# Two slots instead of one between the three token groups of a head in the delta-rule stage

## What was changed

The three groups of a head stand 0, 2 and 4 slots behind the first instead of 0, 1 and 2. As the scan follows the last group, it moves two slots later against the first group, and the scaling of the keys, which may only overwrite `d_K` after the scan of the head before, moves from the step "zx5" to the step "cross1".

```diff
@@ -2454,8 +2454,8 @@
             return ublock(ps[HALVES[q], y_bank(g) + off, :], n)
         STAGES_OF_GROUP = ["g", "tca", "first"] + [x for k in range(1, NLEV) for x in (f"y{k}", f"zx{k}")] + ["cross1", "cross2", "w"]
         PER = len(STAGES_OF_GROUP)
-        LATER = (0, 1, 2)
-        Q_AT, K_AT = STAGES_OF_GROUP.index("y2"), STAGES_OF_GROUP.index("zx5")
+        LATER = (0, 2, 4)
+        Q_AT, K_AT = STAGES_OF_GROUP.index("y2"), STAGES_OF_GROUP.index("cross1")
         NST = NT
         NUP = NT - 1
```

## What the kernel has to compute

```python
kb = kc * bc[..., None]
t_mat = jnp.where(strict, jnp.einsum('bnhid,bnhjd->bnhij', kb, kc) * decay, 0.0)
rhs = jnp.concatenate([vc * bc[..., None], kb * jnp.exp(gc)[..., None]], axis=-1)
sol = lax.linalg.triangular_solve(jnp.eye(CHUNK, dtype=F32) + t_mat, rhs, left_side=True, lower=True)
u, w = sol[..., :dv], sol[..., dv:]
att = jnp.einsum('bnhid,bnhjd->bnhij', qc, kc) * decay
...
def step(s, inp):
    u_n, w_n, att_n, qd_n, kd_n, gl_n = inp
    v_new = u_n - jnp.einsum('bhcd,bhdv->bhcv', w_n, s)
    o_n = jnp.einsum('bhcd,bhdv->bhcv', qd_n, s) + jnp.einsum('bhij,bhjv->bhiv', att_n, v_new)
    s = s * jnp.exp(gl_n)[..., None, None] + jnp.einsum('bhcd,bhcv->bhdv', kd_n, v_new)
    return s, o_n
```

## The kernel as it stood

| | |
|---|---|
| time, median of 3 | 1958.54 us (1958.21 to 1967.2) |
| profiled execution | 1959.11 us, its span 1957.1 us |
| busy over the span | PE 1734.9 us (89%), DVE 898.4 (46%), ACT 739.0 (38%), POOL 327.8 (17%) |
| busy from 1560 to 1850 us (290 us) | PE 245.36, DVE 178.92, ACT 136.52, POOL 76.15 |

### Its profile

How to read it: one execution, slowest core, us unless ns; L and a number is a source line. 1 busy time by engine, 2 the same in 40 slices (tenths; PEclk the granted TensorE clock), 3 DMA queues, 4 the chain that set the end, 5 groups by cost and what they waited for, 6 DMA issues and landing times.

```text
span 1957.1 us, 31591 instructions
## 1 busy us (share of the span) xinstructions
PE 1734.9 (89%) x13068; PEld 1175.9 (60%) x13068; DVE 898.4 (46%) x1653; ACT 739.0 (38%) x1558; POOL 327.8 (17%) x325
## 2 busy tenths in 40 slices
PE   2996999889899998899997899998999879988898
PEld 1663444334455554477565665468887768888686
DVE  1577555301122235533465553146667355765532
ACT  2452444440122222422353455145556344454421
POOL 0000567670000000000000344000000043221000
PEclk8997899989899999999998899999999999998899
DMA  8102000002200026244302000312222331224032
GB/s 331 48 3 89 1 1 1 1 36 91 72 1 1 1 90 209 81 151 151 112 22 78 1 1 1 122 59 69 81 92 85 132 99 57 87 72 133 4 124 94
DMA packets 68604, 140.98 MB, mean 72 GB/s; under 512 B 6165, under 2 KB 32089, under 8 KB 68334
## 3 DMA queue, kind: packets, MB, share of 16 engines
q1 hardware_dynamic: 47342, 80.05, 12.0%
q0 software_dynamic: 8640, 33.75, 5.0%
q10 hardware_dynamic: 12480, 25.17, 3.6%
HBM read 107.71 MB, written 31.17 MB: 71 GB/s over the span
## 4 chain that ended last, share of the span: by engine, by line
PE 70%; DVE 8%; ACT 6%; issue 6%; DMA 3%; POOL 2%; DVEq 1%; POOLq 1%; ACTq 1%; PEld 1%; SPq 0%; PEldq 0%
PE ps L1082 7%; PE ps L558 7%; PE ps L1505 3%; PE ps L1144 3%; PE ps L569 3%; PE ps L1531 3%; PE ps L1337 3%; PE ps L1339 3%; PE ps L1338 3%; PE ps L942 3%; PE ps L904 3%; PE ps L927 2%; DVE work L973 2%; POOL work L878 2%; PE ps L928 2%
## 5 line engine op out<-in xcount | busy, mean ns | idle before, releaser
L878 POOL TENSOR_TENSOR work<-gg,work 128x512 f32<-128x512 f32 (+3 forms) x208 | 227.2, 1112 | 209.9 <-ACT gg L1041 170.2
L973 DVE TENSOR_REDUCE work<-ps 128x1 f32<-128x512 f32 (+2 forms) x272 | 145.1, 562 | 121.2 <-PE ps L904 119.3
L1041 ACT ACTIVATE gg<-ps 128x512 f32<-128x512 f32 (+3 forms) x256 | 128.6, 517 | 145.8 <-PE ps L928 86.5
L1082 PE MATMUL ps<-hT,wring 128*128 128x512 f32 (+1 forms) x384 | 132.6, 506 | 4.3 <-DVEq L186 4.3
L558 PE MATMUL ps<-wring,hT 128*128 128x512 f32 x288 | 131.2, 610 | 3.3 <-ACT hT L431 3.3
L904 PE MATMUL ps<-kA,qA 128*128 128x128 f32 (+3 forms) x336 | 114.7, 379 | 17.0 <-DVE window_r L961 5.8
L1337 PE MATMUL ps<-hT_r,f_yh 128*128 128x512 f32 x288 | 117.3, 407 | 6.2 <-DVE wring_r L1402 6.2
L942 PE MATMUL ps<-gg,work 128*64 128x512 f32 (+3 forms) x512 | 120.1, 549 | 0.9 <-ACT gg L1041 0.9
L927 PE MATMUL ps<-qA,kA 128*128 128x512 f32 (+3 forms) x256 | 108.6, 424 | 13.1 <-ACT gg L1041 9.9
L1339 PE MATMUL ps<-hT_r,f_yl 128*128 128x512 f32 x288 | 115.3, 400 | 0.0
L1082 PEld LDWEIGHTS ps<-hT,wring 128*128 128x128 f32 x384 | 65.0, 197 | 71.9 <-issue 65.0
(11 more groups left out here) (410 smaller groups left out, 3670.6 us busy)
## 6 DMA issues: line engine op xcount, KB each, us to landing
work<-in_w_mod ACTq DMA_DIRECT2D x10, 2048.0 KB, 13.0
work<-in_x_sample SPq DMA_DIRECT2D x16, 512.0 KB, 6.7
wring<-in_w_in_even POOLq DMA_DIRECT2D x4, 2048.0 KB, 9.4
out_y_sample<-work SPq DMA_DIRECT2D x16, 512.0 KB, 3.1
work<-out_y_sample SPq DMA_DIRECT2D x16, 512.0 KB, 4.9
wring<-in_w_in_odd POOLq DMA_DIRECT2D x3, 2048.0 KB, 9.1
wring<-in_w_in_odd POOLq DMA_DIRECT2D x12, 512.0 KB, 6.9
yA_gated<-work SPq DMA_DIRECT2D x8, 576.0 KB, 2.8
```

The lines of the kernel that those rows point to most:

```text
L878: mm = pool.tensor_tensor(to, pT[2 * (i % 2) + j][:, 0:(qb - qa) * P], to, ALU.add)
L973: v.tensor_reduce(dst, src, AX.X, ALU.max).then_inc(sm("mx_used"), 1)
L1041: act.activation(pT[2 * (i % 2) + j][:, 0:n], ps[:, ST_BANKS[j], 0:n], ACT.Exp, scale=0.125).then_inc(sm("p_done"), 1)
L1082: mm = pe.matmul(ps[:, n % 2, 0:m], w[:, k, b * P:(b + 1) * P], hT[:, k, o:o + m], start=(k == 0), stop=(k == KD - 1))
```

## Expected

TensorE was taken to set the pace mid-head, with VectorE's chain ahead of it at handovers. Sum: 1958.5 + 4 (start) + 2 (end) + 0 (handovers) = 1964 us, range 1953 to 1975.

## Timing with the edit

The edit cost 0.57% of the run time.

The changed kernel takes 1969.86 us (median of 20 runs, 1963.08 to 1977.48), the kernel before 1957.69 us beside it. The ratio is 1.0057 with a 95% interval of 1.0046 to 1.0069, so about 11 us more.

The account below looks back on a forecast made before the run.

Parts of the forecast that it names:

- In the middle of a head: Mid-head, TensorE sets the pace; slot pairs hold the same matmuls, VectorE (11.02 of 20) and ScalarE have slack: nothing expected.
- At the handovers: Where one head hands over to the next: VectorE's work unchanged, burst spread, so 0, between -2 and +2 us at each of three.
- At the start: Pipeline filling: a second and part of a third group's wait for GpSimd show, about 4 us after the filler work.
- At the end: Pipeline draining: last group's correction and 1.60 us "w" matmuls stand alone for two slots, behind copies: about 2 us.
- the strongest way to a clearly slower end: At each handover: VectorE's setup, no longer covered by the scan, adds some 3 us, giving 1974 us; chance of slower 0.32.

## Afterwards

### Why the prediction was right on the direction and wrong on the cause

The prediction gave 1964 us as the likeliest time, in a range of 1953 to 1975 us, with most weight (0.56) on a change within 0.5%. The kernel took 1969.86 us, 0.57% more (interval 0.46 to 0.69%). It is in the range, on the side that was forecast, and about twice as far from the start as the sum of 5.5 us said. The cause is another: inside the scans TensorE now waits 11.8 us for steps on VectorE that the new order puts ahead of the scan's own. That the range held is in part luck: a loss of about 22 us and a gain of about 11, neither of them in the sum, left a difference near it.

**In the middle of a head the prediction expected nothing.** This step failed, and the main cause of the slowdown lies here. TensorE was full in mid-head before, and VectorE was busy 11.0 of 20 us; the prediction took the rest as slack. But the scan of a head is a loop through TensorE, ScalarE and VectorE, and VectorE works through its steps in the order of the slots. With the groups two slots apart, the y steps of all three groups fall into one slot, and the scaling of the queries (about 1.4 us each) in that slot stands between the y copies and the scan's own state update and output copy. The scaling of the beta keys and the last group's decays came under the scan in the same way. In the three scans that run under another head TensorE waited 11.8 us, where it had waited 0, and they took 120.2 us instead of 107.5. With these three helper steps moved by one slot and nothing else changed, the waits were 0 again and the scans took 108.1 us. Moving only the scaling of the queries brought the kernel from 1969.86 to 1961.22 us.

**At the handovers it counted 0, since VectorE's work is unchanged.** This failed too. Between the last step of one scan and the first of the next, the three handovers took 85.4 us before and 78.8 after. The prediction did not see that the later scan is itself worth something. With the groups one slot apart and only the scan and the key scaling moved, the kernel took 1948.26 us, 0.9943 of the kernel before; with the key scaling alone 1.0001. So the change is a gain of about 11 us and a loss of about 22 us in one: the spacing costs twice what the result shows. Of this loss 12.3 us lie in the three scans and 6.0 in the handovers, by one profiled execution each.

**At the start it counted about 4 us, for a second and part of a third wait for GpSimd.** The size was near, the mechanism right in part. The waits for GpSimd's first masks were 4.97 and 1.41 us before and 7.39, 2.05 and 2.06 us after, 5.1 us more. The second group's wait, hidden before, shows (2.05 us), and the third group's grew by 0.65; but 2.4 us are growth of the first wait, which was not foreseen. Other waits shrank, so all waits up to the first scan rose by 2.0 us and the stretch by 4.8. For the rest, the granted clock was 0.91 instead of 1.00 from 1580 to 1600 us; what that made of the 2.8 us was not isolated.

**At the end it counted about 2 us, for matmuls of the last group that stand alone.** Wrong in sign: the last handover was 28.4 us before and 22.1 after. With the groups one slot apart and the scan moved it was 20.0 us. That part of its matmuls now runs under the scan before follows from the slot order; it was not measured by itself. There are losses at the end, but of another kind: the same matmuls took longer, the last twelve of step "w" 2.68 us instead of 1.60, and the last scan 23.1 instead of 21.7.

**As the strongest way to a clearly slower end it named VectorE's setup, no longer covered by the scan.** VectorE was the right engine, but it was the cover that hurt: setup that moved under the scan delayed it.

What stays open: with all three helper steps moved, and so the scans' waits wholly removed, the kernel still took 1.0019 of the kernel before, and with the scaling of the queries and of the beta keys moved 1.0024, while the one with groups one slot apart took 0.9943. In the first of these runs the decays, one slot earlier, lengthened the handovers, to 84.7 us against 73.3 in the second; that move alone brought the kernel to 1.0082. In the second the profiled stage was in fact 4.7 us shorter than before the change, but began 4.6 us later, in work that was not edited; why is not known. Nor was it isolated how the later scan gains its 11 us: in the profiled stage, 9.7 us shorter, about 3.6 us are waits, and the rest goes with a higher granted clock in the three handovers (1.00, 1.00 and 0.91, against 0.88, 0.94 and 0.76 before).

### What to carry to other kernels

In a software pipeline, a busy share of 55% on a helper engine is no slack if a tight loop passes through that engine: read what stands ahead of the loop's small steps in that engine's queue, slot by slot. Where two kinds of step alternate, a spacing of an even number of slots lines up like steps of all groups, and a helper step that belongs to them comes on top of their burst, in front of the loop; moving one kind of helper step, of about 1.4 us each, by one slot was worth about 8.6 us. And when a change has two parts, time each by itself: here one was worth 11 us and the other hid it.

### What the hardware showed that was not expected

**A two-input VectorE step lengthens while GpSimd works.** The query scaling (128x768, both inputs in SBUF) took 1.25 us where a GpSimd step of 0.86 us had begun 0.43 us before it, 1.61 us where such a step had begun less than 0.1 us before it, and 0.95 us with no GpSimd step beside it (in the run with the queries moved). The beta keys' scaling, of the same shape, took 0.95 and 1.60 us. Before the change none of the 24 scalings in the stage began within 0.1 us behind a GpSimd step; after it nine do, and take 1.59 to 1.61 us. VectorE's groups in the kernel after (line, engine, instruction, tiles, shapes, count, busy and mean ns), then GpSimd beside two of them (the first row is two steps, the second of which begins at 1641.77 us):

```profile
L2783 DVE TENSOR_TENSOR work<-work 128x768 f32<-128x768 f32 x8 | 10.8, 1355 | 0.0
L2787 DVE TENSOR_TENSOR work<-work 128x768 f32<-128x768 f32 x6 | 8.4, 1397 | 0.0
```
```profile
1640.94 1.69 POOL L2848 TENSOR_TENSOR work<-work,con 128x384 f32<-128x384 f32 x2 [2.78 <-PE ps L2632]
...
1660.16 0.86 POOL L2848 TENSOR_TENSOR work<-work,con 128x384 f32<-128x384 f32 x1 [6.12 <-PE ps L2632]
1660.24 1.60 DVE L2783 TENSOR_TENSOR work<-work 128x768 f32<-128x768 f32 x1
```

The means of these groups were 949 and 1249 ns before. The step of 1.61 us that began at 1641.83 lay beside GpSimd until 1642.63, 0.80 us, and was 0.66 us longer than the shortest (1.61 - 0.95). The other way round it is GpSimd that is longer: a scaling of the beta keys at 1668.14 us kept its 0.95 us, and the GpSimd step that began 0.24 us behind it took 1.43 us instead of 0.86. The Trainium skill, page "SBUF — State Buffer", section "SBUF: two separate sides", says that a VectorE instruction with two SBUF inputs and a GpSimd instruction that reads SBUF exclude each other on a shared pair of ports; this trace agrees with that in that of two such steps the one that began later was longer, here by 0.57 and 0.66 us.

**A gap on TensorE may cost again in clock.** In the kernel before, TensorE stood still for 2.40 us ("issue") at 1661.5 us, and twelve matmuls soon after took 2.44 us; with the scan later, the longest wait in that handover is 1.06 us, and the same twelve matmuls take 1.60 us. TensorE's timeline before and then with the scan later and the groups one slot apart:

```profile
1663.89 0.28 PE L2639 MATMUL ps<-wring 64*64 64x64 f32 x3 [2.40 <-issue]
...
1669.98 2.44 PE L2661 MATMUL ps<-hT,work 128*128 128x128 f32 x12
```
```profile
1670.24 1.60 PE L2662 MATMUL ps<-hT,work 128*128 128x128 f32 x12 [0.71 <-ACT hT L2721]
```

The granted clock of the 20 us at this handover was 0.83 before and 1.00 with the scan later. That the gap brought the lower clock was seen in this order, not isolated. What "issue" waits for, the profile does not show; but for 1.05 us before the first step of a scan, those in the handovers fall in runs of 64x64 matmuls, and they sum to 11.0 us before and 1.5 us with the scan later.
